# Encoder layer on one core: the high and low parts of streamed weight tiles, made by casting and adding DMAs

**Profile.** How to read it: one execution, slowest core, us unless ns; L and a number is a source line. 1 busy time by engine, 2 the same in 40 slices (tenths; PEclk the granted TensorE clock), 3 DMA queues, 4 the chain that set the end, 5 groups by cost and what they waited for, 6 DMA issues and landing times. The chain is left out here.

```text
span 2578.6 us, 35519 instructions
## 1 busy us (share of the span) xinstructions
PE 2556.6 (99%) x12927; PEld 2287.9 (89%) x12927; DVE 1861.8 (72%) x3100; ACT 1250.3 (48%) x2166; POOL 184.7 (7%) x316
## 2 busy tenths in 40 slices
PE   8999999999999999999999999999999999999999
PEld 6877777788878887888888899999999999999999
DVE  4776658887888697968884687657667875765765
ACT  6345544468337844683563444335335443533532
POOL 0110021101011111110101100000000100000000
PEclk9999999999999999999999999999999999999999
DMA  9967789734554465447439542222223522221212
GB/s 350 348 229 237 261 290 345 276 112 164 205 206 137 146 246 212 162 159 263 155 122 357 178 148 68 66 60 68 66 61 116 171 66 62 66 66 61 67 58 70
DMA packets 139757, 419.11 MB, mean 163 GB/s; under 512 B 24160, under 2 KB 38880, under 8 KB 122944
## 3 DMA queue, kind: packets, MB, share of 16 engines
q1 hardware_dynamic: 113632, 317.93, 36.5%
q0 software_dynamic: 25952, 98.92, 10.0%
HBM read 328.01 MB, written 88.77 MB: 162 GB/s over the span
## 5 line engine op out<-in xcount | busy, mean ns | idle before, releaser
L1477 ACT ACTIVATE part_hi<-part_raw 128x512 fp32r<-128x512 f32 x396 | 247.6, 627 | 387.7 <-DMA part_raw<-w_pass_t 158.4
L2224 PE MATMUL bank<-hw_hi,weights 128*128 128x462 f32 (+3 forms) x1408 | 420.8, 373 | 0.0
L1751 DVE SCALAR_TENSOR_TENSOR cc<-win,par,cc 128x512 f32<-128x512 f32 x600 | 408.4, 745 | 0.0
L2384 PE MATMUL bank<-mid,part_hi 128*128 128x414 f32 x1408 | 376.9, 348 | 2.5 <-DVE mid L1986 2.0
L1930 DVE TENSOR_TENSOR part_lo<-part_raw,part_hi 128x512 fp32r<-128x512 f32 x396 | 271.0, 689 | 136.1 <-ACT part_hi L1477 130.6
L2175 PE MATMUL bank<-h_hi,weights 128*128 128x512 f32 x1104 | 354.6, 394 | 0.0
L2224 PEld LDWEIGHTS bank<-hw_hi,weights 128*128 128x128 f32 x1408 | 264.9, 188 | 37.0 <-issue 12.2
L2384 PEld LDWEIGHTS bank<-mid,part_hi 128*128 128x128 f32 x1408 | 263.3, 188 | 4.3 <-DVE mid L1986 3.4
L2224 PE MATMUL bank<-hw_lo,weights 128*128 128x464 f32 (+3 forms) x704 | 259.3, 368 | 0.0
L2175 PEld LDWEIGHTS bank<-h_hi,weights 128*128 128x128 f32 x1104 | 207.3, 188 | 51.2 <-issue 5.9
L2370 PE MATMUL bank<-T_hi,part_hi 128*128 128x414 f32 (+1 forms) x704 | 246.2, 350 | 0.5 <-DVE e L1954 0.5
(11 more groups left out here) (221 smaller groups left out, 4283.0 us busy)
## 6 DMA issues: line engine op xcount, KB each, us to landing
weights<-weight_scratch SPq DMA_DIRECT2D x88, 1024.0 KB, 6.0
wraw<-w_ffn_t SPq DMA_DIRECT2D x88, 512.0 KB, 3.5
part_raw<-w_ffn_t SPq DMA_DIRECT2D x176, 256.0 KB, 2.7
weight_scratch<-weights POOLq DMA_DIRECT2D x22, 1024.0 KB, 7.7
wraw<-w_down_t SPq DMA_DIRECT2D x44, 512.0 KB, 3.5
part_raw<-w_pass_t SPq DMA_DIRECT2D x88, 256.0 KB, 2.6
cat_hi<-cat_scratch SPq DMA_DIRECT2D x10, 1024.0 KB, 6.8
cat_lo<-cat_scratch SPq DMA_DIRECT2D x10, 1024.0 KB, 8.9
```

The lines of the kernel that those rows point to most:

```text
L1477: nc.scalar.activation(p_hi[k % HI_RING][:], p_raw[part_of(k)][:], ACT.Copy).then_inc(s_whi, 1)
L1751: nc.vector.scalar_tensor_tensor(acc, win[i][:, tap:tap + TB], w_tap, acc, ALU.mult, ALU.add).then_inc(s_cv, 1)
L2224: mm = nc.tensor.matmul(out, l[:, k, :], r[:, k, cols], start=(k == 0 and j == 0), stop=(k == KT - 1 and j == 2))
L2384: mm = nc.tensor.matmul(bank[BANK_Y[n % 4]][:, 0:TP], l[:, (deep * o + t) % KH, :], mid2[:, t, part, i, :], start=(t == 0 and z == 0), sto ...
```

**Starting point.**

- time, median of 3: 2582.58 us (2579.39 to 2584.51)
- span of the profiled execution: 2578.6 us
- TensorE matmul (PE): 2556.6 us busy, 99%
- VectorE (DVE): 1861.8 us, 72%
- ScalarE (ACT): 1250.3 us, 48%
- GpSimd (POOL): 184.7 us, 7%
- DMA: 419.11 MB, mean 163 GB/s
- DMA, queue of GpSimd: 98.92 MB, 10.0% of 16 engines' span
- DMA, queue of SyncE: 317.93 MB, 36.5%

**Reference program.**

```python
h = _rms(x, norm1_g)
q, k, v, c = jnp.split(h @ w_in, [512, 640, 768], axis=-1)
attn = _window_attention(_rms(q), _rms(k), v, sink)        # band of +-128, 8 heads of 64, 2 kv heads
u = silu(_layernorm(_dwconv(a * sigmoid(gate), 31 taps)))  # a, gate = split(c)
x = x + jnp.concatenate([attn, u], axis=-1) @ w_out
h2 = _rms(x, norm2_g)
g = silu(_dwconv(h2 @ ffn_w_gate, 3 taps))                 # d_ff = 2816
x = x + (g * (h2 @ ffn_w_up)) @ ffn_w_down
```

**Patch.** Every split tile from the fifth slot on is made in three steps. GpSimd's queue issues a DMA that casts the tile from HBM into the high half; ScalarE writes the negative of the high half into the low half; GpSimd's queue issues a second DMA that reads the tile from HBM again and adds it to the low half. VectorE's subtraction is left out for these tiles. In GpSimd's program the order at slot n is: the adding DMA of tile n+2, which waits for ScalarE's negative; the store of tile n+1, if there is one; the casting load of tile n+3, which waits for the end of slot n-1. The first four tiles are made as before, and so are those that come back already split. The semaphores of the residual loads `s_yl` are shared by two tiles each.

```diff
+DMA_SPLIT = [SPLIT[n] and n >= RING for n in range(SLOTS)]
...
             def load_weight(n):
+                if DMA_SPLIT[n]:
+                    sp.wait_ge(s_used, n - RING + 1)
+                    return
...
+            def load_weight_high(n):
+                pool.wait_ge(s_used, n - RING + 1)
+                if STORES[n - RING]:
+                    pool.wait_ge(s_wst[n % RING], 16 * STORED[n - RING])
+                pool.dma_start(whi[n % RING], weight_source(n)).then_inc(s_wadd[n % RING], 16)
+
+            def add_weight_low(n):
+                pool.wait_ge(s_whi, SPLITS[n])
+                pool.dma_start(wlo[n % RING], weight_source(n), accum_op=ALU.add).then_inc(s_wadd[n % RING], 16)
+
             def store_weight(n):
-                pool.wait_ge(s_wlo, SPLITS[n])
+                if DMA_SPLIT[n]:
+                    pool.wait_ge(s_wadd[n % RING], 32 * ADDED[n])
+                else:
+                    pool.wait_ge(s_wlo, SPLITS[n])
...
             for n in range(SLOTS + 1):
                 before = SLOT[n - 1] if n > 0 else (None,)
+                if n + AHEAD < SLOTS and DMA_SPLIT[n + AHEAD]:
+                    add_weight_low(n + AHEAD)
                 if n + 1 < SLOTS and STORES[n + 1]:
                     store_weight(n + 1)
+                if n + RING - 1 < SLOTS and DMA_SPLIT[n + RING - 1]:
+                    load_weight_high(n + RING - 1)
...
             def weight_high(n):
-                act.wait_ge(s_rw[n % RING], 16 * (n // RING + 1))
+                if DMA_SPLIT[n]:
+                    act.wait_ge(s_wadd[n % RING], 32 * ADDED[n] - 16)
+                else:
+                    act.wait_ge(s_rw[n % RING], 16 * LOADED[n])
...
+                if DMA_SPLIT[n]:
+                    nc.scalar.activation(wlo[n % RING], whi[n % RING].bitcast(F32), ACT.Copy, scale=-1.0).then_inc(s_whi, 1)
+                    return
                 nc.scalar.activation(whi[n % RING], wraw[n % RING][:], ACT.Copy).then_inc(s_whi, 1)
...
-                if RING <= n + AHEAD < SLOTS and SPLIT[n + AHEAD]:
-                    weight_low(n + AHEAD)
...
             def weight_ready(n):
-                if SPLIT[n]:
+                if DMA_SPLIT[n]:
+                    pe.wait_ge(s_wadd[n % RING], 32 * ADDED[n])
+                elif SPLIT[n]:
                     pe.wait_ge(s_wlo, SPLITS[n])
```

More of the change, by code:

```diff
@@ L123 @@
 SPLITS = [sum(SPLIT[:n + 1]) for n in range(SLOTS)]
+DMA_SPLIT = [SPLIT[n] and n >= RING for n in range(SLOTS)]
+LOADED = [sum(not x for x in DMA_SPLIT[n % RING:n + 1:RING]) for n in range(SLOTS)]
+ADDED = [sum(DMA_SPLIT[n % RING:n + 1:RING]) for n in range(SLOTS)]
 STORED = [sum(STORES[n % RING:n + 1:RING]) for n in range(SLOTS)]
@@ L393 @@
 Y_PLAIN, H_PLAIN, DN_PLAIN = 2 * KT * PLAIN, FT * PLAIN, 2 * (KT - 1) * PLAIN
-TILES_IN = [len(range(i, SLOTS, RING)) for i in range(RING)]
+TILES_IN = [sum(not x for x in DMA_SPLIT[i::RING]) for i in range(RING)]
 AT_PROD = {p: k for k, p in enumerate(PROD)}
@@ L711, in encoder_layer @@
         s_wlo = sem("weight_lo_ready")
+        s_wadd = [sem(f"weight_hi_loaded_then_lo_added{i}") for i in range(RING)]
         s_wst = [sem(f"weight_stored{i}") for i in range(RING)]
@@ L798, in encoder_layer @@
         s_mlo = sem("mid_lo_ready")
-        s_yl = [sem(f"y_residual_loaded{i}") for i in range(KT)]
+        s_yl = [sem(f"y_residual_loaded{i}") for i in range(KT // 2)]
         s_y = sem("y_ready")
@@ L844, in x2_stores, with weight_source @@
             return 16 * KT * (c + 1)
+        def weight_source(n):
+            s = SLOT[n]
+            if s[0] == "A":
+                return w_in[s[2]]
+            if s[0] == "O":
+                return w_out[s[2]]
+            if s[0] == "G":
+                return w_ffn[2 * (FH * s[2] + s[3]) + s[4]]
+            return w_down[s[2], s[3]]
         X_FROM = (R_X - R_MID) // (2 * 4 * M_PITCH)
@@ L927, in load_y @@
                 sp.wait_ge(s_x2st, x2_stores(needs_chunk(w)))
-                sp.dma_start(yb[:, o, 0:WIDTH[w]], x2_d[o, :, 1 + window_start(w):1 + window_start(w + 1)]).then_inc(s_yl[o], 16)
+                sp.dma_start(yb[:, o, 0:WIDTH[w]], x2_d[o, :, 1 + window_start(w):1 + window_start(w + 1)]).then_inc(s_yl[o // 2], 16)
             def load_pair_window(q, b):
@@ L1900, in y_add @@
                 if h == 0:
-                    dve.wait_ge(s_yl[o], 16 * (w + 1))
+                    dve.wait_ge(s_yl[o // 2], 32 * (w + 1))
                 else:
@@ L1996, in pair_y_add @@
                     if F == 0:
-                        dve.wait_ge(s_yl[i], 16 * (PLAIN + q + 1))
+                        dve.wait_ge(s_yl[i], 16 * (2 * PLAIN + q + 1))
                     else:
@@ L2159, in weight_ready @@
             def weight_ready(n):
-                if SPLIT[n]:
+                if DMA_SPLIT[n]:
+                    pe.wait_ge(s_wadd[n % RING], 32 * ADDED[n])
+                elif SPLIT[n]:
                     pe.wait_ge(s_wlo, SPLITS[n])
                 else:
-                    pe.wait_ge(s_rw[n % RING], 16 * (n // RING + 1))
+                    pe.wait_ge(s_rw[n % RING], 16 * LOADED[n])
             def project(n, c, f):
@@ L2346, in pair_product @@
                 gate = gi % 2 == 0
-                pe.wait_ge(s_wlo, SPLITS[-1] + k + 1)
+                pe.wait_ge(s_wlo, RING + k + 1)
                 if g == 0:
```

**Forecast.** TensorE was taken as the bound before, with GpSimd's serial loop of 6.7 us a tile coming onto the path. 2583 + 127 (G and D tiles) + 20 (first 130 us) + 8 (first O phase) = 2738; predicted 2735 us, range 2590 to 2890.

**Effect.** New time over old: 1.183, so slower.

The changed kernel takes 3056.03 us (3047.29 to 3059.35, four runs) against 2582.43 us; the ratio is 1.183, 95% interval 1.181 to 1.185. It is 474 us slower.

The account below looks back on a forecast made before the run.

Parts of the forecast that it names:

- VectorE's subtraction: In the G phase, 1.22 us a tile, said to lie off the path; removing it gives back at most 8 us.
- the loop through GpSimd's order: In GpSimd's program, one load, one negative and two issues must pass in series for each tile.
- the length of the loop: GpSimd's serial turn for each tile, about 6.7 us against 5.74 us between tiles before.
- the load's landing: Casting load on GpSimd's queue, 5.6 us, midway between 3.5 us for 512 KB and 7.7 us for 1 MB.
- the two issues: DMA issues in GpSimd's program, said to pass in series for each tile; given no time of their own.
- 1.0 us a tile: Slowdown for each of the 132 G and D tiles, 127 us in all.
- the start: First 130 us: 20 us for ten more 512 KB reads and the stores; first O phase: 8 us for eight tiles.

**Why the direction was right and the size was wrong.**

**Main cause.** The changed kernel is 474 us slower because GpSimd's program issues the casting load of tile n+3 behind the adding DMA of tile n+2, and that add has to wait for ScalarE's negative. So the tiles are made one after the other: add issued, load issued, load landed, negative, next add. With the load put ahead of the add (and of the store, where a slot has one) and all transfers kept, the kernel took 2671 us instead of 3056, which is 385 of the 474 us. Of the remaining 88 us, 55 went when, in that order, the second DMA also wrote the tile instead of adding it, so that no low part was formed: 2615 us. The last 33 us were not taken apart.

**Right, as far as the record shows: VectorE's subtraction was off the path.** The prediction gave it at most 8 us. No wait of TensorE before the change was for the subtraction, and the kernel with the load first and a plain second DMA, whose VectorE is also 164 us lighter, took 33 us more than the kernel before, not less.

**Right: the loop through GpSimd's order becomes the bound.** With the negative alone shortened by 0.75 us a tile, the span fell by 108.5 us (150 tiles x 0.75 = 112). With the adding DMA cut to one eighth of its bytes, the load behind it landed 1.8 us sooner, and the G and D phases fell by 1.7 us a tile. Both are what a serial loop gives.

**Wrong: the length of the loop, put at 6.7 us.** The prediction added 5.6 us for the load's landing and 1.06 for the negative. One turn in a D phase took 8.43 us: 0.57 from the add's issue to the load's, 6.51 until ScalarE could start, 1.06 for the negative, 0.29 to the next add; the pace of the adds in a G phase was 8.85 us. About half of the error in that turn is the load's landing, 5.6 us assumed against 6.5 (median of all tiles 6.7). The other half, 0.9 us, are the two issues, named in the prediction but left out of its sum. The loss is the difference of the loop and the old pace of 5.74 us, so an error of some 2 us in the loop counts in full: 1.0 us a tile was forecast and 2.85 came, 127 us against 376.5 for the 132 tiles of the G and D phases.

**Why the landing was mis-sized.** It was placed midway between a 512 KB load that landed in 3.5 us and a 1 MB store in 7.7 us, as if only bytes stood ahead. But the transfer ahead adds. Written plainly instead of added, in the changed kernel's order, the same 512 KB landed in 4.0 us instead of 5.6, the load behind it in 5.1 instead of 6.7, and the time fell by 210 us. The Trainium skill's page "DMA: Bandwidth & Descriptors", section "Anatomy of one DMA — SWDGE (gpsimd) path", fits about 2.0 us and bytes over 436 GB/s to a DMA from GpSimd; an estimate by it is 3.2 us for 512 KB. The shortest casting load here took 3.7 us, near it, but the median was 6.7, so in this loop the measurement decides.

**Wrong: the start, 28 us forecast and 90.6 measured.** The prediction took the first stage to be short of DMA rate and added bytes. In fact the DMA share fell there, from 0.93 to 0.79 over the first 130 us, and the adds of the input projection were issued every 11.8 us (29.0 to 135.4 us, nine intervals):

```profile
0.00:130.00 130.00, 84.62 (x315) 65.39 (x316) 36.06 (x50) 46.92 (x59) 22.61 (x39) 0.85 0.79 250
...
L1092 POOL DMA_DIRECT2D weights<-w_in_t x10: 863/874/923, 29.0 to 135.4; - x10
```

The same loop ran there, with a 1 MB store issued between the add and the load. The bytes show once the loop is open: with the load issued first the DMA engines are 99% busy from 20 to 130 us, and the start is 38 us longer than before the change; with a plain second DMA as well they are full at 354 GB/s, and it is 20 us longer.

**The clock.** The granted clock fell to a mean of 0.91 in the G and D phases, and the busy time of the same matmuls grew there from 963.9 to 1075.3 us. It was low after waits. From 60 to 66 us, behind a wait of 3.54 us for a tile, it was 0.50 (1.2 GHz) and a weight load took 0.33 us; in the next 3 us it was 0.98 and one took 0.19. With the load issued first the mean was 0.99, so the fall goes with TensorE's waits. What it cost by itself was not tried. At least part of it hides in the waits: a D slot that began at 818.96 us took 6.84 us where the next took 5.35 (granted clock 0.50 from 820.5 to 822.0), and TensorE still waited 1.75 us for the tile after it.

**What to carry to other kernels.**

When an engine's program waits for one step of a tile before it issues the first step of the next tile, price the whole turn of that loop (every issue, the landing, the compute) and compare it with the pace of the bound engine. A ring of buffers gives no overlap if one queue's order makes the tiles serial; put the prefetch ahead of the issue that has to wait. Here that gave back 385 us, but even then the kernel was 3.5% slower than before: it had taken work from VectorE, for which TensorE did not wait, and added 150 reads of 512 KB. The Trainium skill's page "DMA: Bandwidth & Descriptors", section "SWDGE vs HWDGE vs iDMA", says that both casting and accumulating are for GpSimd's queue only; here all of them ran there, so such a split shares one program, whose order then has to be checked first.

**What the hardware showed that was not expected.**

An adding DMA is dearer than a plain one of the same bytes. In the serial order 512 KB landed in a median of 5.6 us added and 4.0 us plain; with the load issued first, in 7.3 and 5.1 us, and there the DMA engines were 90% busy at 247 GB/s with adding, and 77% busy at 255 GB/s without. GpSimd's issue record was 0.87 us for the add against 0.53 for the plain DMA, and 0.87 also for an add of one eighth of the bytes; but in the serial order the next DMA was issued 0.57 and 0.52 us behind it, so the loop hardly saw that.
